# A hybrid block's first projections: x loaded turned and unscaled for the first channel tile, roots applied to the products

**Trace summary.** The page is one execution under the profiler, slowest core; times in us unless marked ns, Lnnn a source line. Parts: engine busy times, 40 slices in busy tenths (PEclk is TensorE's granted clock), DMA queues, the critical chain, the costliest instruction groups (busy, mean ns, idle before and its releaser), DMA issues.

```text
span 1939.6 us, 34852 instructions
## 1 busy us (share of the span) xinstructions
PE 1904.7 (98%) x12360; PEld 1442.8 (74%) x12361; DVE 1023.9 (53%) x2829; ACT 439.3 (23%) x966; POOL 455.7 (23%) x434
## 2 busy tenths in 40 slices
PE   8999999989999999999999999999999999999997
PEld 5555554468887778888877888888888888888874
DVE  5999973365555455555545555444444444443332
ACT  4367583121111111111111111111111111110110
POOL 3110110011222112112221211333333333322223
PEclk9999999999999999999999999999999999999999
DMA  7000226358999999999999999999999998887762
GB/s 249 1 1 1 71 60 247 107 184 309 347 354 339 354 354 353 346 338 355 350 343 354 354 348 348 321 319 319 319 319 317 310 311 307 300 299 262 235 215 47
DMA packets 248770, 517.28 MB, mean 267 GB/s; under 512 B 13265, under 2 KB 29165, under 8 KB 248720
## 3 DMA queue, kind: packets, MB, share of 16 engines
q1 hardware_dynamic: 223392, 453.50, 64.8%
q0 software_dynamic: 25312, 63.08, 12.5%
q10 hardware_dynamic: 16, 0.00, 0.0%
HBM read 483.49 MB, written 33.05 MB: 266 GB/s over the span
## 4 chain that ended last, share of the span: by engine, by line
PE 93%; DVE 4%; ACT 1%; DMA 1%; issue 1%; POOL 1%; POOLq 0%; DVEq 0%
PE bank L1230 51%; PE bank L1247 23%; PE bank L1445 6%; PE bank L1321 4%; PE bank L1261 3%; DVE arena L974 2%; PE bank L1357 2%; PE bank L1367 1%; PE bank L1395 1%; PE bank L1615 0%; PE bank L1419 0%; PE bank L1548 0%; PE bank L1404 0%; POOL rs L445 0%; DMA arena<-token_rows,idx_next 0%
## 5 line engine op out<-in xcount | busy, mean ns | idle before, releaser
L1230 PE MATMUL bank<-arena 128*128 128x128 f32 (+5 forms) x8192 | 997.8, 283 | 2.0 <-issue 2.0
L1230 PEld LDWEIGHTS bank<-arena 128*128 128x128 f32 x8192 | 985.9, 191 | 16.9 <-issue 16.9
L1247 PE MATMUL bank<-arena 128*128 128x512 f32 x1024 | 448.5, 594 | 0.0
L419 POOL DMA_INDIRECT arena<-token_rows,idx_q x256 | 248.4, 970 | 709.9 <-PE bank L1230 661.2
L1247 PEld LDWEIGHTS bank<-arena 128*128 128x128 f32 x1024 | 191.2, 190 | 228.7 <-issue 228.7
L835 DVE TENSOR_SCALAR arena<-bank,b1c 128x256 f32<-128x256 f32 x256 | 123.5, 483 | 402.0 <-PE bank L1230 393.4
L556 ACT ACTIVATE arena<-arena 128x256 f32<-128x256 f32 x256 | 106.7, 417 | 860.4 <-DVE arena L835 860.4
L883 DVE STREAM_TRANSPOSE arena<-arena 128x256 f32<-128x256 f32 x256 | 87.3, 408 | 196.9 <-DMA arena<-token_rows,idx_q 196.9
L974 DVE SCALAR_TENSOR_TENSOR arena<-arena,cols 128x512 f32<-128x512 f32 (+1 forms) x226 | 182.3, 807 | 12.8 <-ACT arena L622 5.8
L428 POOL DMA_INDIRECT out<-arena,idxq_cur x56 | 91.3, 1631 | 165.8 <-DVE arena L902 153.3
L847 DVE SCALAR_TENSOR_TENSOR arena<-arena 128x256 f32<-128x256 f32 x256 | 108.8, 425 | 38.0 <-DVE arena L844 9.9
(11 more groups left out here) (235 smaller groups left out, 1103.6 us busy)
## 6 DMA issues: line engine op xcount, KB each, us to landing
arena<-in_w SPq DMA_DIRECT2D x192, 2048.0 KB, 13.7
arena<-in_b SPq DMA_DIRECT2D x32, 512.0 KB, 13.3
arena<-in_x SPq DMA_DIRECT2D x16, 512.0 KB, 5.4
token_rows<-arena SPq DMA_DIRECT2D x8, 576.0 KB, 3.2
out<-arena SPq DMA_DIRECT2D x8, 512.0 KB, 5.7
arena<-in_b SPq DMA_DIRECT2D x128, 32.0 KB, 11.9
arena<-token_rows,idx_q POOLq DMA_INDIRECT x256
arena<-in_w_in SPq DMA_DIRECT2D x2, 1536.0 KB, 10.8
```

The lines of the kernel that those rows point to most:

```text
L419: pool.indirect_dma_start(out=gath_q[:, g, :], out_offset=None, in_=quads_d, in_offset=bass.IndirectOffsetOnAxis(ap=idx_q[:, g:g + 1], axis=0)
L1230: last = mm(bank[m % 2][:, side * SLOTS:side * SLOTS + n], w1_sb[:, k, lo:lo + P], xT[:, k, 0:n], start=k == 0, stop=k == KD - 1)
L1247: last = mm(bank[4 + b][:], act[:, m, 0:P], w2_sb[:, m, b * HALF:(b + 1) * HALF], start=m == 0, stop=m == MT - 1)
```

**Old kernel.**

| what | value |
|---|---|
| time before, median of 3 runs | 1945.91 us (1942.98 to 1947.94) |
| the profiled execution's own time | 1941.44 us |
| its span in the profile | 1939.6 us |
| TensorE (PE) busy | 1904.7 us, 98% of the span |
| VectorE (DVE) busy | 1023.9 us, 53% |
| ScalarE (ACT) busy | 439.3 us, 23% |
| GpSimd (POOL) busy | 455.7 us, 23% |
| PE busy in the first 20 us | 12.12 us |
| DVE busy, 40 to 60 us | 19.32 us |
| DMA share and rate, 20 to 40 us | 0.90, 319 GB/s |
| DMA share, 40 to 60 us | 0.00 |

**Reference program.**

```python
def rms_norm(x, g):
    xf = x.astype(jnp.float32)
    y = xf * lax.rsqrt(jnp.mean(xf * xf, axis=-1, keepdims=True) + EPS)
    return (y * g.astype(jnp.float32)).astype(x.dtype)
...
def conformer_conv_group(a, conv_w, conv_b, ln_g, ln_b):
    val, gate = a[..., :D_CONV], a[..., D_CONV:]
    z = val * jax.nn.sigmoid(gate)
    z = lax.conv_general_dilated(
        z, conv_w[:, None, :].astype(z.dtype), window_strides=(1,),
        padding=[(CONV_WIDTH - 1, 0)],
        dimension_numbers=("NWC", "WIO", "NWC"),
        feature_group_count=D_CONV) + conv_b
    z = layer_norm(z, ln_g, ln_b)
    return jax.nn.silu(z)
...
        u = rms_norm(h, norm1_g)
        proj = u @ w_in
...
        conv_out = conformer_conv_group(proj[..., :c0], conv_w, conv_b, conv_ln_g, conv_ln_b)
        attn_out = swa_sink_attention(proj[..., c0:c1], proj[..., c1:c2], proj[..., c2:],
                                      q_norm_g, k_norm_g, sinks)
        mixed = jnp.concatenate([conv_out, attn_out], axis=-1)
        h = h + mixed @ w_out
        v = rms_norm(h, norm2_g).reshape(B * S, D)
        h = h + moe(v, router_w, router_b, w1, b1, w2, b2).reshape(B, S, D)
```

**Modification.** The host lays out some inputs anew: x turned (features by tokens), the weights of channel tile 0, and gains, biases and taps as columns. The turned x is loaded straight into `uT`, its gain is applied there by VectorE, and the two early units are multiplied from it without the roots. The roots of the tokens are spread over the partitions by TensorE, and GpSimd multiplies gate and value with them; the sigmoid follows. x by tokens is loaded too, behind, and normalized and turned into `uT` as before, for all other products: the first half of the tokens behind the early units, the second half behind the first query transposes in the loop. The transposes of gains and biases are gone. The projection weights of queries, keys and values are now loaded ahead of the other convolution weights.

```diff
-        xin = part(144.5, NT, D)
+        xin = [part(176.5, D)] + [part(144.5 + 4 * t, D) for t in range(1, NT)]
...
+        def load_first(queue, side, b):
+            at = (side * KD + 4 * b) * P
+            queue.dma_start(w_cv[:, 4 * b:4 * b + 4, side * D_CONV:side * D_CONV + P],
+                            w_first[:, at:at + 4 * P].rearrange("p (k n) -> p k n", k=4)
+                            ).then_inc(w_first_in[side][b], 16)
...
+            small = [(b1T[:], b1_columns), (rw[:].rearrange("p k e -> p (k e)"), router_columns),
                      (sink[:], rows(sinks, 1).to_broadcast([P, NH])),
                      (rb[:], rows(router_b, 1).to_broadcast([P, NE]))]
             assert len(small) == N_SMALL
 
+            for k in range(KD):
+                sp.dma_start(uT[:, k, 0:HALF], x_turned[k * P:(k + 1) * P, 0:HALF]).then_inc(xt0_in[k], 16)
+            for b in range(2):
+                load_first(sp, 0, b)
             load_x(range(4))
-            load_cv(0, 0, P)
-            for dst, src in as_rows:
-                sp.dma_start(dst, src).then_inc(rows_in, 16)
+            for b in range(KD // 2):
+                sp.dma_start(uT[:, 2 * b:2 * b + 2, HALF:], x_turned[2 * b * P:2 * (b + 1) * P, HALF:]
+                             .rearrange("(k p) s -> p k s", p=P)).then_inc(xt1_in[b], 16)
             load_x(range(4, NT))
             for dst, src in small:
                 sp.dma_start(dst, src).then_inc(small_in, 16)
-            load_cv(1, P, D_CONV - P)
             sp.dma_start(w_qkv, w_in[:, 2 * D_CONV:].rearrange("(k p) n -> p k n", p=P)).then_inc(wqkv_in, 16)
+            for side in (1, 0):
+                at = side * D_CONV + P
+                sp.dma_start(w_cv[:, :, at:at + D_CONV - P], w_in[:, at:at + D_CONV - P].rearrange("(k p) n -> p k n", p=P)
+                             ).then_inc(wcv_in, 16)
...
+            def early_glu(h):
+                half = slice(h * HALF, (h + 1) * HALF)
+                pool.wait_ge(rs_spread, h + 1)
+                pool.wait_ge(glu_ev, 2 * (h + 1))
+                pool.tensor_tensor(sigb[:, h, :], sigb[:, h, :], rsB[:, half], ALU.mult).then_inc(gate_scaled, 1)
+                link(pool.tensor_tensor(valb[:, h, :], valb[:, h, :], rsB[:, half], ALU.mult))
+                pool.wait_ge(early_sig, h + 1)
+                pool.tensor_tensor(zT[:, 0, PAD + h * HALF:PAD + (h + 1) * HALF], sigb[:, h, :], valb[:, h, :], ALU.mult
+                                   ).then_inc(z_ready, 1)
+
+            for t in range(4):
+                x_rsqrt(t)
+            early_glu(0)
+            for t in range(4, NT):
+                x_rsqrt(t)
+            early_glu(1)
+            pool.wait_ge(ut_mm, KD)
+            pool.memset(kT[:, 0:CHUNK], 0.0).then_inc(k_clear, 1)
             qk_rsqrt(0)
...
+            a.dma_start(cols[:], columns).then_inc(cols_in, 16)
+            for b in range(2):
+                load_first(a, 1, b)
...
+            def spread_rs(h):
+                a.wait_ge(spread_x_mm, h + 1)
+                a.activation(rsB[:, h * HALF:(h + 1) * HALF], bank[6][:], ACT.Copy).then_inc(rs_spread, 1)
...
-            a.wait_ge(cols_done, 1)
-            for i in range(EARLY):
-                a.wait_ge(glu_mm, i + 1)
-                take_gate(i, bank[2 * i + 1])
-                take_val(i, bank[2 * i])
-                tap_zero(i)
+            def take_early(h):
+                a.wait_ge(glu_mm, h + 1)
+                a.activation(sigb[:, h, :], bank[2 * h + 1][:], ACT.Copy).then_inc(glu_ev, 1)
+                take_val(h, bank[2 * h])
+
+            def early_sigmoid(h):
+                a.wait_ge(gate_scaled, h + 1)
+                a.activation(sigb[:, h, :], sigb[:, h, :], ACT.Sigmoid).then_inc(early_sig, 1)
+
+            for t in range(4):
+                square_x(t)
+            take_early(0)
+            spread_rs(0)
+            early_sigmoid(0)
+            a.wait_ge(cols_in, 16)
+            tap_zero(0)
+            for t in range(4, NT):
+                square_x(t)
+            take_early(1)
+            for g in range(0, KD, 2):
+                take_uT(g)
+            spread_rs(1)
+            early_sigmoid(1)
+            tap_zero(1)
...
                 take_qT(s)
+                if s == 0:
+                    for g in range(KD, 2 * KD, 2):
+                        take_uT(g)
...
-            v.wait_ge(g1_mm, 1)
-            v.tensor_copy(cols[:, G1:G1 + KD], bank[7][:, 0:KD]).then_inc(g1_done, 1)
-
...
-            for t in range(4):
-                norm_x(t)
-            v.wait_ge(g1_done, 1)
-            for g in range(1, KD, 2):
-                take_uT(g)
+            def apply_gain(k, h):
+                u = uT[:, k, h * HALF:(h + 1) * HALF]
+                v.tensor_scalar(u, u, col(G1 + k), None, ALU.mult).then_inc(gained, 1)
+
+            v.wait_ge(cols_in, 16)
+            for k in range(KD):
+                v.wait_ge(xt0_in[k], 16)
+                apply_gain(k, 0)
...
+                v.wait_ge(xt1_in[k // 2], 16)
+                apply_gain(k, 1)
+            def norm_x(t):
+                v.wait_ge(xrs, t + 1)
+                v.tensor_scalar(xin[t], xin[t], rs[:, 0, t:t + 1], None, ALU.mult).then_inc(u_ready, 1)
+
+            def take_uT(g):
+                h, k = divmod(g, KD)
+                v.wait_ge(ut_mm, g + 1)
+                v.tensor_scalar(uT[:, k, h * HALF:(h + 1) * HALF], turned_bank(g)[:], col(G1 + k), None, ALU.mult
+                                ).then_inc(ut_dve, 1)
+
+            for t in range(4):
                 norm_x(t)
-            v.wait_ge(cols_mm, 1)
-            v.tensor_copy(cols[:, KD:30], bank[3][:, KD:30])
-            v.tensor_copy(cols[:, CW:CW + CT * WIDTH], bank[3][:, CW:CW + CT * WIDTH]).then_inc(cols_done, 1)
-            for g in range(KD + 1, 2 * KD, 2):
-                take_uT(g)
             v.wait_ge(consts, 1)
...
             v.wait_ge(small_in, 16 * N_SMALL)
-            v.wait_ge(cols_done, 1)
             for k in range(KD):
                 v.tensor_scalar(rw[:, k, :], rw[:, k, :], col(G2 + k), None, ALU.mult)
-            v.wait_ge(b1_mm, 1)
-            link(v.tensor_copy(b1T[:], bank[2][:]))
...
-            some_taps(16, EARLY)
+            some_taps(3, EARLY)
+            for g in range(1, KD, 2):
+                take_uT(g)
+            some_taps(3, EARLY)
+            for t in range(4, NT):
+                norm_x(t)
+            some_taps(5, EARLY)
             norm_qk(0, EARLY)
+            for g in range(KD + 1, 2 * KD, 2):
+                take_uT(g)
             for s in ATTN:
...
-            pe.wait_ge(g1_in, 16)
-            pe.transpose(bank[7][:, 0:KD], rows30[0:KD, :], ident[0:KD, 0:KD]).then_inc(g1_mm, 1)
-
...
-            def gated(i, side, dst, ks=range(KD), turned=None):
+            def gated(i, side, dst, ks=range(KD)):
                 c, h = divmod(i, 2)
                 lo = side * D_CONV + c * P
                 for k in ks:
-                    if turned is not None:
-                        pe.wait_ge(ut_act if k % 2 == 0 else ut_dve, turned * (KD // 2) + k // 2 + 1)
+                    if i < EARLY:
+                        pe.wait_ge(gained, h * KD + k + 1)
+                        if i == 0:
+                            pe.wait_ge(w_first_in[side][k // 4], 16)
+                    else:
+                        all_turned(h)
                     last = mm(dst[:], w_cv[:, k, lo:lo + P], uT[:, k, h * HALF:(h + 1) * HALF],
                               start=k == 0, stop=k == KD - 1)
                 return last
 
-            trans_first()
-            pe.wait_ge(wcv_in[0], 32)
-            pe.wait_ge(ut_dve, 1)
-            gated(0, 1, bank[1], turned=0)
-            turn_cols()
-            gated(0, 0, bank[0], range(4))
-            trans_u(range(KD, KD + 4))
-            gated(0, 0, bank[0], range(4, KD)).then_inc(glu_mm, 1)
-            trans_u(range(KD + 4, 2 * KD))
-            turn_b1()
-            pe.wait_ge(cols_done, 1)
-            gated(1, 1, bank[3], turned=1)
-            pe.wait_ge(b1_done, 1)
+            def all_turned(h):
+                pe.wait_ge(ut_act, KD // 2 * (h + 1))
+                pe.wait_ge(ut_dve, KD // 2 * (h + 1))
+
+            def trans_u(h):
+                pe.wait_ge(u_ready, 4 * (h + 1))
+                if h == 0:
+                    pe.wait_ge(glu_ev, 2)
+                else:
+                    pe.wait_ge(q_ev, 1)
+                for g in range(h * KD, (h + 1) * KD):
+                    if g >= 4:
+                        pe.wait_ge(ut_act if g % 2 == 0 else ut_dve, g // 2 - 1)
+                    for t in range(4):
+                        last = pe.transpose(turned_bank(g)[:, t * P:(t + 1) * P],
+                                            xin[4 * h + t][:, (g - h * KD) * P:(g - h * KD + 1) * P], ident[:])
+                    last.then_inc(ut_mm, 1)
+
+            def spread_x(h):
+                pe.wait_ge(xrs, 4 * (h + 1))
+                if h == 1:
```

(107 more changed lines are left out.)

11 lines of the change are left out of this document (2 added, 9 removed).

**Outcome.** Slower: a run takes 0.53% more time than it did.

| | before | changed |
|---|---|---|
| median | 1943.77 us (1941.08 to 1947.94, 6 runs) | 1954.59 us (1951.61 to 1957.7, 6 runs) |
| ratio to before | | 1.0053, 95% interval 1.0042 to 1.0065 |
| the profiled execution | 1941.44 us, span 1939.6 us | 1953.91 us, span 1952.2 us |
| mean granted TensorE clock of it | 0.996 | 0.990 |

By the medians the kernel became 10.8 us slower, 0.56% (the table's estimate of the ratio is 1.0053, and its interval leaves out 1). The forecast was 1947 us, 1941.5 to 1952.

What follows compares the result with a forecast made beforehand. TensorE was taken to bound the front, with only a shift of the front counting. The 4 us won there are paid back and VectorE is no better off, so 0 to 3 us later: 1947 us, range 1941.5 to 1952.

Steps and rivals of the forecast that it cites:

- The front's gain: Ahead of the loop: first product near 5 us for 13.84, first k and v product about 42 us for 45.94.
- the gain is paid back by the 32 transposes of the second half inside the loop: Behind the first query transposes: they cost TensorE about 5 us with evictions, repaying the 4 us won before the second query projection.
- VectorE's term: Front: VectorE no better off, taps from near 34 us with other work mixed in; transposes of 88.71 us come near 90 us.
- the sixteen gains: VectorE's 16 gains, mixed with four scalings and eight evictions into its work that begins near 34 us.
- Sum: 0 to 3 us later: Whole kernel: the front's shift carried into the time, 0 to 3 us later, as all behind the loop is untouched.
- The strongest way to slower: Small inputs land late, VectorE's taps and evictions slip 4 us, hold the transposes twice; the loop carries 7 us: 1953 us.
- The chance of 0.16 given to slower: Whole kernel: chance 0.16 of slower by over 0.3%, beside 0.73 within 0.3% and 0.11 faster.

**Why the prediction was wrong.**

The kernel became 10.8 us slower (1954.6 us for 1943.8 us). The main cause is that VectorE comes late with its scaled queries, because work that used to lie ahead of its convolution taps now lies among them: eight evictions and four scalings, 13.5 us with their waits. With ten taps (9.4 us of VectorE) left out of both kernels, the loop over token tiles of the changed one runs 0.2 us behind the other, where it runs 8.0 us behind with all taps. The clock adds to that: TensorE idled twice for VectorE, and its clock fell in the wake of both gaps. With products of no use in the gaps alone, the loop was 5.2 us behind in place of 8.0 us. So 5.2 us of the loop's delay are lateness at full clock and 2.8 us go with the clock. The remaining 2.8 us of the 10.8 us lie behind the loop, where the clock differs between executions of one kernel; their cause is open. (With the gaps filled the median fell by 5.4 us, to 1949.2 us, at a mean clock of 0.9945 for 0.9895; 2.6 us of that lie behind the loop.)

- The front's gain was forecast right in its size, in part by luck. The first k and v product was to come at about 42 us for 45.94 us; it came at 41.54 us. TensorE's first product came at 6.68 us for the forecast 5 us, and the second early unit ended at 36.9 us for the forecast 35. Against that, the transposes behind it were to be held up by VectorE's evictions, 7 us in all to the k and v product; it took 4.6 us, and the evictions waited for TensorE.
- That the gain is paid back by the 32 transposes of the second half inside the loop was right as a mechanism. Forecast 5 us with their evictions, measured 6.3 us (5.32 us of transposes and 0.94 us of waiting); at full clock, in the run with the gaps filled, they took 3.98 us and the wait. But the forecast had no gap ahead of the first query transposes, and one of 2.24 us stood there for 0.36 us. So the kernel was 3.8 us behind at the second query projection, where the forecast had it about even.
- The step that failed by most is VectorE's term, "near 90 us" for the second query transposes, 1.3 us later than 88.71 us. Its lateness was named, and mis-sized: they came at 93.92 us, 5.2 us later, and with the gaps filled still at 92.46 us. The taps started earlier than forecast (32.60 us for 34 us), and the sixteen gains that the forecast counted among them lay ahead of them, from 4.5 to 24.6 us; so what was missing lies in the rest. The evictions in the loop held VectorE for 6.7 us at 64.6 us, of which 3.7 us are waits for TensorE, itself slow there; the first four took 4.1 us with their waits, and the scalings 2.7 us. GpSimd is another piece: beside its multiplications three taps took 1.65 us for 0.76 us, 2.7 us in all. Without the two multiplications by the spread roots for each early unit the six taps there took 1.8 us less, the first gap fell from 2.24 to 0.47 us, and the delay in the loop from 8.0 to 5.9 us.
- The second step that failed is the last one, from lateness to time: "Sum: 0 to 3 us later". It took lateness at its own length and put the clock at nothing. But behind the gap of 2.24 us the granted clock was 0.66 from 65 to 70 us, and behind the gap of 3.27 us it was 0.50 from 94 to 98 us, which is 1.2 GHz for 2.4 GHz; the transposes there took 5.32 us for 3.98 us at full clock, the products of a convolution unit's gate 9.29 us for 7.03 us. The kernel before stayed at 1.00 behind its gap of 1.96 us, so nothing in its front warned of it; but its trace held the sign further on, a clock of 0.61 from 258 to 262 us behind short gaps between 249 and 257.6 us. The Trainium skill, "TensorE: Matmul & The Clock Gate", section "What's actually happening", says that the default state is the throttled one and that activity releases it. The trace agrees: the clock fell behind both gaps and was back at 1.00 from 70 and from 100 us, while TensorE worked.
- The strongest way to slower was the right one in kind, VectorE's taps and evictions slipping and holding the transposes twice, at 1953 us. Its condition, small inputs that land late, did not come about: they had landed by 31.2 us. The slip came without it. The chance of 0.16 given to slower was too low for a queue as full as VectorE's (19.32 us busy of 20 from 40 to 60 us before the change).

Two repairs that one would try first don't reach the cause. With three full and seven half taps merely put off, the two gaps closed, and a gap of 6.07 us opened one tile later, behind the softmax maximum: the loop was 7.7 us late for 8.0, the time 1950.7 us. With the second half turned ahead of the loop again, the delay in the loop halved to 4.0 us, and a gap of 3.72 us stood where 2.24 us had been: the time was 1949.2 us.

Open: what sets the long stretch of low clock behind the loop (262 to 277 us in the changed kernel's profiled execution), which comes and goes between executions and kernels. In the run with the gaps filled it was there too, shorter, and the median clock over ten runs was that of the kernel before; whether the early gaps act on it is not shown. Open too is what decides whether the clock falls behind a gap: the gaps of 1.96 and 2.24 us differed in length, and in what followed them, a convolution unit's products after the first and 32 transposes after the second, each behind the few query transposes.

**What to carry to other kernels.**

An earlier start of the first engine is worth nothing by itself when a second engine is full behind it: count what that second engine has to do between its first unit of bulk work and the first result that is waited for, and what was moved into that stretch. Putting off bulk work on a full engine moves the gap, it doesn't close it. And price a gap of TensorE with the clock behind it: here the work behind gaps of 2.24 and 3.27 us took 1.3 and 2.8 us longer than at full clock, and products of no use in them brought the loop 2.8 us forward.

**What was unexpected of the hardware.**

- A gap of 2.24 us on TensorE was followed by a mean clock of 0.66 from 65 to 70 us; one of 1.96 us in the kernel before, with other work behind it, by no fall.
- Products whose result nobody reads, 1.89 us and 3.19 us of them in the two gaps, brought the median from 1954.6 to 1949.2 us and the loop 2.8 us forward.
- The same 32 transposes took 3.75 us at a clock of 1.00 with no gap ahead of them, and 5.32 us behind the gap of 2.24 us.
- The time of one and the same kernel follows its clock: 31 executions of the kernel before lie between 1940.82 us at 0.996 and 1948.15 us at 0.990; a thousandth of mean clock goes with about 1.1 us (a straight line through the 31).
- VectorE's taps beside GpSimd's multiplications in SBUF took more than twice as long, 1.65 us for 0.76 us.
